# Hybrid four-layer backbone: layer 2's adaLN sums formed by GpSimd and ScalarE inside the first delta-rule stage, and attention's own sums placed later

### What is the reference?

```python
for i in range(DEPTH):                                  # DEPTH = 4, D_MODEL = 1024
    mod = jax.nn.silu(c) @ ada_w[i] + ada_b[i]          # ada_w[i]: 1024 x 3072, float32
    mod_c = jax.nn.silu(c_ctx) @ ada_w[i] + ada_b[i]
    shift, scale, gate = jnp.split(mod[:, None, :], 3, axis=-1)
    shift_c, scale_c, gate_c = jnp.split(mod_c, 3, axis=-1)
    h_lat = rmsnorm(x_lat, norm_pre[i]) * (1.0 + scale) + shift
    h_ctx = rmsnorm(x_ctx, norm_pre[i]) * (1.0 + scale_c) + shift_c
    y_ctx, y_lat = mixer(h_ctx, h_lat, with_ctx_out)
    x_lat = x_lat + gate * rmsnorm(y_lat, norm_post[i])
    if with_ctx_out:
        x_ctx = x_ctx + gate_c * rmsnorm(y_ctx, norm_post[i])
```

### What does the change do?

The adaLN phase forms two layers' modulation instead of three. Layer 2's now comes from the transposed copy as well, in layer 0's delta-rule phase: `env.x` is overwritten by the two condition rows, two weight tiles and two product tiles, GpSimd multiplies after it has capped a head's decay rows, ScalarE sums at positions 11, 12, 13 and 15 and issues the next loads at 17, and VectorE adds the bias at the end. `x` and `ctx` are loaded again behind the last store of the phase, and VectorE waits for them in the output phase. In attention the same class is used, with the SiLU of the conditions moved from the first instructions to slot -9, the sums to 24 slots from -5 to 23, and three tile buffers instead of two.

```diff
--- before.py
+++ after.py
@@ -139,7 +139,7 @@
         env = Env()
         env.raised = []
         env.nc, env.ctx, env.a, env.counted = nc, ctx, a, {}
-        env.lead, env.tail_load = {}, {}
+        env.lead, env.tail_load, env.x_back = {}, {}, {}
         sb = lambda n, s, d=F32: ctx.enter_context(nc.sbuf_tensor(n, s, d))
         env.cst = sb("cst", [P, CST_W])
         env.mask = sb("mask", [P, MASK_W], U32)
@@ -319,7 +319,7 @@
 ADA_CHUNKS = 3 * D // 512
-ADA_LAYERS = DEPTH - 1
+ADA_LAYERS = DEPTH - 2
 ADA_TILES = 3 * D // P
 ADA_ARENA = [("w", (ADA_CHUNKS, KD, 512)), ("cc", (KD, 32)), ("part", (2, 512)), ("sel", (2,)), ("rows", (5, P)), ("junk", (2, D))]
@@ -535,8 +535,81 @@
         return self.sem, self.step
+class ModRows:
+    def __init__(self, env, layer, cond, tiles, prods):
+        self.env, self.layer, self.cond, self.tiles, self.prods = env, layer, cond, tiles, prods
+        every = [(m, s) for m in range(ADA_TILES) for s in range(2)]
+        self.cond_ld = Seq(env, "lru_pad", [(s,) for s in range(2)], 16)
+        self.ready = Seq(env, "lru_u_done", [("silu",)])
+        self.tile_ld = [Seq(env, ("lru_w_u", "lru_w_z", "lru_w_g")[i], [(m,) for m in range(ADA_TILES) if m % len(tiles) == i], 16)
+                        for i in range(len(tiles))]
+        self.product_done = Seq(env, "lru_iu", every)
+        self.summed = Seq(env, "lru_b", every)
+        self.biased = Seq(env, "lru_scan", [(s,) for s in range(2)])
+    def term(self, m, s):
+        return self.tiles[m % len(self.tiles)] if s else self.prods[m % len(self.prods)]
+    def load_cond(self, sp):
+        for s, name in enumerate(("c", "c_ctx")):
+            sp.dma_start(self.cond[:, s], flat_dram(self.env.a[name]).partition_broadcast(P)).then_inc(*self.cond_ld.up(s))
+    def load(self, eng, m):
+        if m >= ADA_TILES:
+            return
+        i = m % len(self.tiles)
+        eng.wait_ge(self.summed.sem, self.summed.at(m - len(self.tiles), 1))
+        eng.dma_start(self.tiles[i], self.env.a["ada_t"][self.layer - ADA_LAYERS, m * P:(m + 1) * P]).then_inc(*self.tile_ld[i].up(m))
+    def silu(self, act):
+        act.wait_ge(self.cond_ld.sem, self.cond_ld.at(1))
+        act.activation(self.cond, self.cond, ACT.Silu).then_inc(*self.ready.up("silu"))
+    def multiply(self, pool, m):
+        if not 0 <= m < ADA_TILES:
+            return
+        i = m % len(self.tiles)
+        if m == 0:
+            pool.wait_ge(self.ready.sem, self.ready.at("silu"))
+        pool.wait_ge(self.tile_ld[i].sem, self.tile_ld[i].at(m))
+        pool.wait_ge(self.summed.sem, self.summed.at(m - len(self.prods), 0))
+        pool.tensor_tensor(self.term(m, 0), self.tiles[i], self.cond[:, 0], ALU.mult).then_inc(*self.product_done.up(m, 0))
+        pool.wait_ge(self.product_done.sem, self.product_done.at(m, 0))
+        pool.tensor_tensor(self.term(m, 1), self.tiles[i], self.cond[:, 1], ALU.mult).then_inc(*self.product_done.up(m, 1))
+    def add_up(self, act, m, s):
+        act.wait_ge(self.product_done.sem, self.product_done.at(m, s))
+        act.activation(self.term(m, s), self.term(m, s), ACT.Copy,
+                       accum_out=self.env.mod[:, self.layer, m, s:s + 1]).then_inc(*self.summed.up(m, s))
+    def finish(self, dve):
+        env, l = self.env, self.layer
+        row = lambda r: env.vec[:, 0, r + 8 * l:r + 8 * l + 8].unsqueeze(2).broadcast_to([P, KD, 2])
+        bias = env.vec[:, 1, ADAB_ROW + ADA_TILES * l:ADAB_ROW + ADA_TILES * (l + 1)]
+        mod = env.mod[:, l]
+        dve.wait_ge(self.summed.sem, self.summed.at(ADA_TILES - 1, 1))
+        for s in range(2):
+            dve.tensor_tensor(mod[:, :, s], mod[:, :, s], bias, ALU.add).then_inc(*self.biased.up(s))
+        dve.wait_ge(self.biased.sem, self.biased.at(1))
+        dve.scalar_tensor_tensor(env.amul[:, l], mod[:, 8:16], 1.0, row(PRE_ROW), ALU.add, ALU.mult)
+        dve.tensor_tensor(env.gmul[:, l], mod[:, 16:24], row(POST_ROW), ALU.mult)
 GU = 2 * GH
 POS = 19
+ROWS_AT = (11, 12, 13, 15)
 EXP_AT = (3, 5)
 NAT_AT = 12
 FILL = (5, 5, 4, 5, 5, 4, 5, 5, 3, 5, 5, 4, 5, 5, 5, 4, 7, 0)
@@ -777,6 +850,15 @@
     if l:
         env.lead[l] = (load_first, first_x, wx.sem, wx.at(-2), before[-2, "X1"][0])
+    rows = None
+    if l == 0:
+        xf = env.x[:].rearrange("p t d -> p (t d)")
+        at = lambda i: xf[:, i * D:(i + 1) * D]
+        rows = ModRows(env, l + 2, xf[:, 0:2 * D].rearrange("p (s d) -> p s d", s=2), (at(2), at(3)), (at(4), at(5)))
+        x_back = Seq(env, "lru_tanh", [(s,) for s in range(2)], 16)
+        env.x_back[l] = (x_back.sem, x_back.at(1))
+    tiles_of = lambda n: range(3 * n // 2, 3 * (n + 1) // 2) if rows and n in U else range(0)
     def ahead(sp):
         wk = w_in.rearrange("(k p) n -> p k n", p=P)
         if l == 0:
@@ -826,6 +908,10 @@
             sp.dma_start(a["rows"][d], R5[32 * d:32 * d + 16]).then_inc(*t_row.up(d, 1))
         sp.wait_ge(t_row.sem, t_row.at(1, 1))
         load_g(0)
+        if rows:
+            rows.load_cond(sp)
+            for m in range(2):
+                rows.load(sp, m)
         for n in SLOTS:
             m = n + 1
             if 0 <= m < GU:
@@ -861,6 +947,10 @@
                 load_tail(GU - 2, TAIL_K)
                 env.tail_load[l](sp)
         sp.wait_ge(st.sem, st.at(GU - 1))
+        if rows:
+            sp.wait_ge(rows.summed.sem, rows.summed.at(ADA_TILES - 1, 1))
+            sp.dma_start(env.x[:, 0:CT, :], a["ctx"].rearrange("o (t p) d -> p (o t) d", p=P)).then_inc(*x_back.up(0))
+            sp.dma_start(env.x[:, CT:NT, :], a["x"].rearrange("o (t p) d -> p (o t) d", p=P)).then_inc(*x_back.up(1))
     def tensor(pe):
         ps = env.ps
@@ -1231,6 +1321,13 @@
                     silu_x(n)
                 if p == 14 and m in U:
                     silu_v(m)
+                if n == -1 and p == 10 and rows:
+                    rows.silu(act)
+                if p in ROWS_AT and ROWS_AT.index(p) // 2 < len(tiles_of(n)):
+                    rows.add_up(act, tiles_of(n)[ROWS_AT.index(p) // 2], ROWS_AT.index(p) % 2)
+                if p == 17:
+                    for t in tiles_of(n):
+                        rows.load(act, t + 2)
                 for use in done[n, p] if n > -2 or p >= 2 else []:
                     keep(n, use)
                 if p == POS - 1 and m in U:
@@ -1401,6 +1498,8 @@
         for n in SLOTS:
             m = n + 1
             for p in range(POS):
+                if p == 0 and n == GU and rows:
+                    rows.finish(dve)
                 if p == 0 and n in U:
                     score(n)
                 if p == NAT_AT and n % 2 and n + 2 in U:
@@ -1477,6 +1576,8 @@
                     pool.tensor_tensor(NLLb[d], NAT[d], v.NLOb[d], ALU.subtract).then_inc(*nlo.up(m, d, "low"))
             if n + 3 in U:
                 capped(n + 3)
+            for t in tiles_of(n):
+                rows.multiply(pool, t)
             if n in TILES and n > -2:
                 squares(n)
             if m in U:
@@ -1910,7 +2011,8 @@
 ATT_Z_LAST = 41
 ATT_OUT = {42: 1, 43: 1, 44: 1, 45: 1, 46: 1, 47: 1, 48: 3, 49: 1, 50: 1, 51: 1}
 ATT_AHEAD = 6
-MOD_TURN = (1, 2, 4, 5, 7, 8, 10, 11)
+MOD_AT = (-5, -3, -2, -1, 1, 2, 3, 4, 5, 6, 7, 8, 10, 11, 13, 14, 15, 16, 17, 18, 19, 20, 22, 23)
+MOD_SILU = -9
 MOD_SLOT = 26
@@ -1964,7 +2066,7 @@
                     ("rot", (SEQ,)), ("sk", (16,)), ("mx", (2, 4)), ("nm", (2, 4)), ("se", (2, 4)), ("es", (2, 4)),
                     ("sums", (2, 4)), ("rec", (2, 4)), ("s", (4, 640), 2), ("pt", (5, 512), 2), ("bandb", (2, P)),
                     ("dup", (2, AHD)), ("pdup", (2, AHD)), ("rot", (SEQ,)), ("kv", (T,))] + [(name + "0", shape) for name, shape in both] +
-              [("cond", (2, D)), ("wt", (D,), 2), ("prod", (D,))])
+              [("cond", (2, D)), ("wt", (D,), 3), ("prod", (D,), 1)])
     v.update({name: [v[name + "0"], v[name + "1"]] for name, _ in both})
     ow, ogated = out_blocks(env)
     out_ld = [Seq(env, f"out_ld{k}", [("w",), ("g",)], 16) for k in range(KD)]
@@ -1991,13 +2093,7 @@
     blocks_of = [(n, i) for n in TILES for i in range(len(blocks(n % NT)))]
     skl = seq("sink_ld", [("all",)], 16)
...
+    rows = ModRows(env, DEPTH - 1, v.cond, v.wt, v.prod)
     cst = seq("cst", [(k,) for k in ("band", "dup0", "dup1", "pdup0", "pdup1")])
     wkv = Seq(env, "gdn_w_v", [(g, i) for g in G for i in range(2)], 16)
     wq = Seq(env, "gdn_w_x", [(g, u) for g in G for u in range(2)], 16)
@@ -2048,25 +2144,12 @@
     def lanes(use):
         return slice(0, CTX) if use[-1] == "0" else slice(CTX, T)
...
     first_kv = flat(v.s[0])[:, 0:D].rearrange("p (k n) -> p k n", k=KD)
     def load_first(sp):
         wk = a["att_w_in"][j].rearrange("(k p) n -> p k n", p=P)
         sp.dma_start(first_kv[:, :, 0:AHD], wk[:, :, KC:KC + AHD]).then_inc(*wkv.up(0, 0))
         sp.dma_start(first_kv[:, :, AHD:P], wk[:, :, VC:VC + AHD]).then_inc(*wkv.up(0, 1))
-
-    def load_tile(eng, m):
-
```

(53 more changed lines are left out.)

### What does the profiler show before the change?

One profiled execution on the slowest core, in us unless ns is written; L12 is line 12 of the kernel. 1 busy time (PEld: TensorE's weight loads), 2 busy tenths in 40 slices (PEclk: granted clock), 3 DMA queues, 4 the chain that ended last, 5 costly groups with the idle time before them and its releaser, 6 DMA issues.

```text
span 3226.0 us, 55513 instructions
## 1 busy us (share of the span) xinstructions
PE 3045.5 (94%) x21473; PEld 1993.3 (62%) x21473; DVE 1792.6 (56%) x3592; ACT 1599.7 (50%) x3422; POOL 999.5 (31%) x701
## 2 busy tenths in 40 slices
PE   5889999999999999999979999797999999999998
PEld 3467777777777754455445555444776777767753
DVE  1256666666666632468523444346676766776632
ACT  3255555555555522177435554335555555655521
POOL 0063343344334300012036421004535344343400
PEclk9889999999999999999989999998999999999999
DMA  9521121121111144122223211102112121221135
GB/s 375 197 77 52 45 71 52 56 71 52 57 52 55 34 145 176 30 61 68 103 87 96 66 59 71 54 23 72 57 54 72 58 70 54 66 60 54 44 122 193
DMA packets 221605, 263.01 MB, mean 82 GB/s; under 512 B 19738, under 2 KB 159268, under 8 KB 221220
## 3 DMA queue, kind: packets, MB, share of 16 engines
q1 hardware_dynamic: 218180, 247.97, 24.1%
q10 hardware_dynamic: 3168, 11.54, 1.1%
HBM read 240.20 MB, written 19.27 MB: 80 GB/s over the span
## 4 chain that ended last, share of the span: by engine, by line
PE 39%; DVE 5%; issue 3%; ACT 2%; POOL 1%; PEld 1%; DMA 0%; SPq 0%; PEldq 0%; ACTq 0%; DVEq 0%; POOLq 0%
PE ps L900 11%; PE ps L2572 6%; PE ps L2160 5%; PE ps L2193 1%; PE ps L1022 1%; PE ps L2213 1%; PE ps L2224 1%; PE ps L979 1%; PE ps L1014 1%; PE ps L1029 1%; PE ps L967 1%; PE ps L969 1%; PE ps L956 1%; DVE arena L1335 1%; POOL arena L2435 1%
## 5 line engine op out<-in xcount | busy, mean ns | idle before, releaser
L900 PE MATMUL ps<-hT,W 128*128 128x512 f32 (+1 forms) x2656 | 1000.8, 506 | 2.6 <-DVEq L192 1.6
L900 PEld LDWEIGHTS ps<-hT,W 128*128 128x128 f32 x2656 | 470.4, 193 | 194.5 <-issue 165.5
L1333 DVE CAST_PREDICATED arena<-mask,ps 128x384 bf16<-128x384 uint32 x448 | 253.0, 565 | 222.8 <-PE ps L969 174.2
L1150 ACT CAST arena<-ps 128x384 bf16<-128x384 f32 x384 | 166.8, 482 | 347.7 <-PE ps L956 346.7
L2572 PE MATMUL ps<-arena 128*128 128x512 f32 x712 | 309.5, 593 | 2.3 <-SPq L192 2.0
L1335 DVE CAST_PREDICATED arena<-mask,ps 128x384 bf16<-128x384 uint32 x448 | 250.4, 559 | 0.0
L2160 PE MATMUL ps<-hT,W 128*128 128x512 f32 (+1 forms) x608 | 222.5, 501 | 15.7 <-ACT arena L2261 9.7
L2572 PEld LDWEIGHTS ps<-arena 128*128 128x128 f32 x712 | 134.0, 190 | 165.9 <-issue 161.6
L1457 POOL TENSOR_TENSOR arena<-arena 128x768 f32<-128x768 f32 (+1 forms) x32 | 44.4, 1387 | 596.2 <-ACT arena L1194 596.2
L1270 DVE SCALAR_TENSOR_TENSOR arena<-arena,vec 128x770 f32<-128x770 f32 (+1 forms) x192 | 205.4, 1070 | 6.8
L969 PEld LDWEIGHTS ps<-arena 128*128 128x128 bf16 x2304 | 144.7, 98 | 55.2 <-issue 50.7
(11 more groups left out here) (309 smaller groups left out, 6361.0 us busy)
## 6 DMA issues: line engine op xcount, KB each, us to landing
W<-in_gdn_w_in SPq DMA_DIRECT2D x95, 512.0 KB, 4.0
arena<-in_ada_w SPq DMA_DIRECT2D x18, 2048.0 KB, 19.5
arena<-decay_sums SPq DMA_DIRECT2D x64, 384.0 KB, 4.1
W<-decay_rows SPq DMA_DIRECT2D x64, 384.0 KB, 5.1
arena<-in_gdn_w_out SPq DMA_DIRECT2D x32, 512.0 KB, 10.8
W<-in_gdn_w_out SPq DMA_DIRECT2D x30, 512.0 KB, 3.4
arena<-gated SPq DMA_DIRECT2D x32, 384.0 KB, 8.5
arena<-in_ada_t ACTq DMA_DIRECT2D x22, 512.0 KB, 3.5
```

The source lines that it names most:

```text
L900: mm = pe.matmul(ps[:, b, 0:t1 - t0], w[:, i, :], env.hT[:, i, t0:t1], start=(i == 0), stop=(i == KD - 1))
L1150: act.copy(half_cols(Xb[d], s, d), ps[:, 2 * d, 0:384].rearrange("p (c b s) -> p c b s", c=NT, s=s)).then_inc(*inxe.up(m, lv, d))
L1333: dve.copy_predicated(half_cols(Mb[d], s, d), wide(env.m4[:, d, lv]), src_m).then_inc(*inm.up(m, lv, d, "m"))
```

### What were the times without the change?

| what | value |
|---|---|
| time, median of 3 runs | 3231.4 us (3229.95 to 3231.57) |
| the profiled execution's own time, and its span | 3227.8 us, 3226.0 us |
| busy: TensorE, VectorE, ScalarE, GpSimd | 94%, 56%, 50%, 31% |
| `ada_w` chunks: loads, size of each | 18, 2048 KB |
| GpSimd product of a 128x1024 tile (L2435): count, mean | 48, 2356 ns |
| first TensorE matmul of layer 0's mixer starts | 120.3 us |
| last store of gated rows of layer 0 issued | 1206.7 us |
| first addition to the residual in layer 0's output phase | 1224.1 us |

### What happened to the run time?

Run time went up by 1.5%.

The changed kernel takes 3276.2 us (median of 4, 3272.6 to 3282.5) against 3230.7 us for the kernel before in the same rounds: a ratio of 1.0147, 95% interval 1.0134 to 1.0160. The profiled execution spans 3277.8 us against 3226.0. The forecast was 3201 us.

A forecast was written before the change was run, and what follows sets the result against it. DMA was taken to bound the start and TensorE layer 0's delta-rule stage. The terms -32.5 - 12 + 6 + 3 + 5 sum to -30.5 us, so 3201 us, between 3184 and 3216.

The forecast's parts named there:

- One layer less of adaLN weights: At the DMA-bound start: one layer fewer takes 12.6 MB off the full queues, 32 to 34 us gained.
- GpSimd's products: Layer 0's delta-rule stage: one or two tiles a slot, up to 9.4 us, should fit GpSimd's 13.0 us idle before the squares.
- The 48 ScalarE sums: Layer 0's delta-rule stage: 48 sums of 1.06 us, some holding up an eviction or the inverse norm, 5 us lost.
- The strongest way to the other side: Layer 0's slots: ScalarE sums delay the inverse norm 2.5 to 3 us in each of 16, giving 3236 us; slower had chance 0.04.
- The extra SiLU: Pipeline fill of layer 0's mixer: 1.9 us of ScalarE and table loads of 1.28 us, about 3 us lost.
- The refetch of the residual: End of layer 0's mixer: 3.1 MB fetched again delay the weights and gated rows behind them, about 6 us lost.
- Attention gains 12 us: Attention's start: with the SiLU later, ScalarE's first eviction no longer waits for the conditions; query weights limit next, about 12 us gained.

### Why was the prediction wrong?

**The main cause.** GpSimd's products of layer 2's modulation run at the same time as VectorE's short convolution in each head's slot (its turn in the pipeline), and the two keep each other off SBUF, for nearly a whole instruction each time. The four convolution instructions took 11.4 us beside four products and 3.7 us alone; the inverse's predicated copies stand behind them on VectorE, TensorE waits for those, and a slot grew from 62.5 to 69.3 us. Heads 1 to 15 took 57.2 us more: TensorE was idle for 32.7 us more, and busy for 24.3 us more, as the granted clock fell to 0.50 in some of these waits and stayed there for some ten microseconds. With the products cut to 8 columns and the sums whole, the kernel took 3219.9 us instead of 3276.2; with the same products and one wait that puts them behind the first convolution, 3228.6 us; with each product in two halves, 3244.5 us. With the sums cut instead it stayed at 3275.8 us. That GpSimd came late with its own results is not it: in halves its work took longer and the kernel less, and in the changed kernel it still idled 6.08 us ahead of a head's squares in a slot with two tiles.

The Trainium skill, "SBUF — State Buffer", section "SBUF: two separate sides", says that VectorE and GpSimd share a port pair under an exclusive lock, taken for a whole instruction by whichever starts first, and that it concerns VectorE instructions with two SBUF inputs or in a two-port mode. These traces agree: a convolution instruction of the two-input kind took 3.0 us beside products of 2.36 us and 1.0 alone, halving the GpSimd instruction brought the convolution from 11.4 to 7.1 us, and predicated copies with one operand in PSUM took 0.55 to 0.58 us beside a product, as without one. The Trainium skill, "VectorE: DVE Perf Modes", section "Mode 2×_2P", says that an fp32 tensor_scalar from SBUF reads through both ports; the convolution's tensor_scalar, 0.61 us alone and 2.35 us beside a product, fits that.

Point by point:

- *One layer less of adaLN weights takes 32 to 34 us off the DMA-bound start.* Right: the first mixer matmul came at 87.3 instead of 120.3 us, 33.0 us earlier; in the four other kernels with the shorter phase it came at 88.7 to 90.6 us, so 30 to 33 us is what the traces show.
- *GpSimd's products, up to 9.4 us a slot, fit in its 13.0 us of idle time.* This step failed. They fit GpSimd's own time: squares and decayed queries were not what cost. But the idle stretch of GpSimd was the very stretch in which VectorE ran the convolution from SBUF (490.6 to 494.4 us in the trace before, just after GpSimd's last instruction at 488.4). The sum had 0 us for it. Cutting the products gave back 54.1 us between the first and the last store of layer 0's gated rows (heads 1 to 15, 949.3 against 895.2) and 7.5 us from the mixer's first matmul to that first store (the fill and head 0, 206.7 against 199.2).
- *The 48 ScalarE sums cost 5 us.* About right in size: with whole sums and small products, heads 1 to 15 took 3.1 us more than before; with small sums and whole products, 5.7 us less than with both. The strongest way to the other side had been put on these sums, 2.5 to 3 us in each slot, which is what did not happen; the slower side came by the other new engine.
- *The extra SiLU costs 3 us in the fill.* Not shown: with the products small, the fill and head 0 took 199.2 us against 194.3, but with nothing changed there, in the kernel with the attention part alone, they took 197.3 us. So 3 us come and go without it.
- *The refetch of the residual costs 6 us.* Right in kind: from the last store of layer 0 to that of layer 1 it was 8.1 us more, 5.2 to 7.7 us in the four other kernels with the refetch, and 0.4 us in the one without. The two loads were issued at 1247.6 us, and the output phase's matmuls waited 3.6 us for the gated rows behind them, at a DMA share of 1.02 (1253 to 1258 us).
- *Attention gains 12 us, since ScalarE's first eviction no longer waits for the conditions.* This step failed too: nothing was gained, and in the changed kernel's trace the stretch was 6.4 us longer. The eviction did come at once, 3.8 us after attention's first matmul instead of 15.6 us. But the waits moved:

```profile
1693.68 0.37 ACT L2343 COPY arena<-ps 128x256 f32<-128x256 f32 x1 [4.63 <-PE ps L2242]
1694.49 0.59 ACT L2343 COPY arena<-ps 128x512 f32<-128x512 f32 x1 [0.44 <-PE ps L2242]
...
1702.09 1.91 ACT L574 ACTIVATE arena<-arena 128x2048 f32<-128x2048 f32 x1 [5.71 <-DMA arena<-in_c_ctx]
...
1737.02 1.06 ACT L592 ACTIVATE arena<-arena 128x1024 f32<-128x1024 f32 x1 [6.51 <-POOL arena L585]
```
  This is ScalarE's timeline in the changed kernel. The SiLU at slot -9 still waits for the conditions' DMA, and the next evictions stand behind it (TensorE waits 5.1 us). Sums now stand at slots where GpSimd has not yet made the products, since those come behind rotary additions in its own order; ScalarE waits 6.5 us there, and TensorE 9.0 us for the eviction behind. The first exponential comes 62.6 us after attention's first matmul instead of 70.9, 8.3 us gained, and by the end of attention it is used up; that the sums at nearly every slot up to 23 do this is not shown, as no run separates it. With attention's part of the change alone the kernel took 3232.2 against 3230.2 us, no gain, and TensorE's waits for evictions came to 16.6 us instead of 19.8. In that kernel VectorE meets products as well: its 128x4 tensor_tensor instructions, two inputs in SBUF, went from 317 and 313 ns to 465 and 412, and its reductions of PSUM stayed at 819, 686 and 419 ns. From layer 1's last store to attention's output phase the kernel with attention's part alone took 2.5 us longer. The difference between it and the changed kernel's 6.4 us goes with the granted clock: of the six kernels with this part four took 521.3 to 521.8 us at a mean of 0.96, two 517.9 and 518.2 us at 0.97, with TensorE idle for 44 to 46 us in all of them. What decides the clock there stays open.

Added up: -33.0 + 12.4 + 57.2 + 8.1 + 6.4 + 0.7 is 51.8 us between the two profiled spans, and 45.5 us between the medians. The products are not the whole miss: with them cut to 8 columns the kernel was 9.5 us faster than the one before, where 30.5 us had been forecast. Most of the rest is the attention term: in that trace the stretch took 5.9 us more, where 12 us less had been booked.

### What carries over to other kernels?

Idle time of GpSimd was not free where VectorE worked from SBUF at the same moment: lay the two timelines over each other before moving work, and count nearly a whole GpSimd instruction (here 2.0 of 2.36 us) for every VectorE instruction that it meets and that reads two tensors from SBUF; the convolution's tensor_scalar, with one, paid as well. If the overlap can't be avoided, shorter GpSimd instructions can halve the price (a convolution of 7.1 instead of 11.4 us, 3.7 alone), and a wait that puts them beside work that reads PSUM can remove most of it (3228.6 instead of 3276.2 us). Where TensorE is the limit, a wait costs more than its length: here 24 us of lower clock came on top of 33 us of idle time. When an in-order engine is freed of one wait, look for the next one in its queue before booking the gain.

### What did the runs show that was not expected?

The cost is mutual: products beside the convolution took up to 3.07 us, alone 2.36 us. And the granted clock went with TensorE's waits: in 400 to 600 us of the changed kernel it was 0.96 on average with 187.4 us busy, where it had been 1.00 with 199.1 us. With the products cut to 8 columns it was 1.00 again over heads 1 to 15.
